# Hybrid mLSTM and stick-breaking layer on 8 cores: two turns moved on TensorE, and the state tiles' turned keys weighted by ScalarE instead of VectorE

**Profiler page.** The page is one execution under the profiler, slowest core; times in us unless marked ns, Lnnn a source line. Parts: engine busy times, 40 slices in busy tenths (PEclk is TensorE's granted clock), DMA queues, the critical chain, the costliest instruction groups (busy, mean ns, idle before and its releaser), DMA issues.

```text
span 244.4 us, 3568 instructions; the slowest of 8 cores (237.9 to 244.4 us)
## 1 busy us (share of the span) xinstructions
PE 230.4 (94%) x1445; PEld 203.6 (83%) x1445; DVE 170.7 (70%) x266; ACT 120.1 (49%) x167; POOL 2.9 (1%) x19
## 2 busy tenths in 40 slices
PE   7899999999899999999899998799999999999791
PEld 7678889999897998788688896689888889999681
DVE  0657552789896982568799800789998999789723
ACT  2657371486639719731732420645436555571322
POOL 4000000000000000000000000000000000000000
PEclk9999999998869999999999999999999999999997
DMA  5999849999504532003104119952236402924002
GB/s 118 322 328 324 272 146 241 324 318 339 205 13 172 206 86 46 0 0 113 62 0 131 44 21 324 223 206 78 94 121 225 172 0 20 381 118 174 0 0 86
DMA packets 12143, 36.99 MB, mean 151 GB/s; under 512 B 1248, under 2 KB 6368, under 8 KB 9824
## 3 DMA queue, kind: packets, MB, share of 16 engines
q1 hardware_dynamic: 11696, 36.48, 46.0%
q10 hardware_dynamic: 432, 0.29, 0.5%
HBM read 35.20 MB, written 0.52 MB: 146 GB/s over the span
## 4 chain that ended last, share of the span: by engine, by line
PE 59%; DVE 15%; DMA 12%; SPq 7%; ACT 4%; issue 2%; DVEq 0%; ACTq 0%
PE ps L532 42%; DMA nat<-in_x 8%; SPq L413 3%; DMA wraw<-in_w_in 3%; PE ps L896 3%; DVE wlo L1255 3%; PE ps L827 2%; SPq L394 2%; PE ps L766 2%; PE ps L770 1%; PE ps L741 1%; DVE mt L1302 1%; DVE v_s L1291 1%; PE ps L820 1%; ACT k_s L925 1%
## 5 line engine op out<-in xcount | busy, mean ns | idle before, releaser
L532 PE MATMUL ps<-whi,ht 128*128 128x256 f32 (+1 forms) x240 | 45.2, 339 | 0.0
L1255 DVE TENSOR_TENSOR wlo<-wraw,whi 128x2048 fp32r<-128x2048 f32 x15 | 34.3, 2285 | 13.1 <-ACT whi L925 12.7
L532 PEld LDWEIGHTS ps<-whi,ht 128*128 128x128 f32 x240 | 36.4, 190 | 5.2 <-issue 1.3
L925 ACT ACTIVATE whi<-wraw 128x2048 fp32r<-128x2048 f32 (+1 forms) x23 | 31.9, 1385 | 12.3 <-DMA wraw<-in_w_in 8.5
L532 PE MATMUL ps<-ht,whi 128*128 128x512 f32 x128 | 30.7, 392 | 2.5 <-ACT whi L925 2.5
L532 PEld LDWEIGHTS ps<-ht,whi 128*128 128x128 f32 x128 | 23.7, 188 | 7.6 <-issue 2.9
L532 PE MATMUL ps<-wlo,ht 128*128 128x256 f32 (+1 forms) x120 | 23.6, 339 | 0.0
L1412 DVE SCALAR_TENSOR_TENSOR k_m<-k_in,pt,k_m 128x512 f32<-128x512 f32 x24 | 18.0, 751 | 3.4 <-ACT k_m L925 2.8
L532 PEld LDWEIGHTS ps<-wlo,ht 128*128 128x128 f32 x120 | 18.4, 190 | 2.1 <-issue 0.2
L1234 DVE SCALAR_TENSOR_TENSOR ht<-x_raw,pt,ht 128x1024 fp32r<-128x1024 f32 (+1 forms) x10 | 10.7, 1070 | 12.2 <-ACT ht L925 12.0
L592 PE MATMUL ps<-ht,whi 128*128 128x512 f32 x64 | 16.9, 397 | 1.1 <-ACT whi L925 1.1
(11 more groups left out here) (261 smaller groups left out, 392.1 us busy)
## 6 DMA issues: line engine op xcount, KB each, us to landing
wraw<-in_w_in SPq DMA_DIRECT2D x12, 1024.0 KB, 6.4
nat<-in_x SPq DMA_DIRECT2D x4, 1024.0 KB, 9.9
x_raw<-in_x_t SPq DMA_DIRECT2D x6, 512.0 KB, 12.4
x_raw<-in_w_out SPq DMA_DIRECT2D x3, 1024.0 KB, 8.9
wraw<-in_w_mem_kv SPq DMA_DIRECT2D x2, 1024.0 KB, 14.4
braw<-in_w_in SPq DMA_DIRECT2D x2, 1024.0 KB, 6.9
x_raw<-in_x_t SPq DMA_DIRECT2D x4, 256.0 KB, 6.3
vraw<-in_w_in SPq DMA_DIRECT2D x1, 1024.0 KB, 18.1
```

Source lines behind the costliest of these rows:

```text
L532: last = pe.matmul(dst, stat(i, k), move(j, k), start=(n == 0), stop=(n == 3 * KT - 1))
L925: return act.activation(dst, src, f, **kwargs)
L1255: dve.tensor_tensor(lo, raw, hi.bitcast(F32), ALU.subtract).then_inc(w_lo, 1)
```

**Timings so far.**

- time, median of 3 runs: 245.8 us (245.12 to 246.02)
- profiled execution: its own time: 246.47 us
- profiled execution: span of the slowest core: 244.4 us (the cores: 237.9 to 244.4)
- TensorE matmuls busy: 230.4 us, 94%
- VectorE busy: 170.7 us, 70%
- ScalarE busy: 120.1 us, 49%
- chain that ended last: PE 59%, DVE 15%, DMA 12%, SP queue 7%, ACT 4%

**Task.**

```python
h = rmsnorm(x, g_pre)
u = h @ w_in                       # 1024 x 1024 by 1024 x 4104
q_m2, k_m2 = silu(causal_dwconv([q_m, k_m]))        # 4 taps
# mLSTM, 4 heads of 128:
C_new = decay[..., None, None] * C + jnp.einsum("bhs,bhsd,bhse->bhde", w_end, kb, vb)
n_new = decay[..., None] * n + jnp.einsum("bhs,bhsd->bhd", w_end, kb)
# stick-breaking attention, 4 heads of 64, for a block of 128 queries:
z = jnp.einsum("bthd,bshd->bhts", qb, kb) * scale
suffix = lax.cumsum(log_1m, axis=3, reverse=True) - log_1m
a = jnp.where(strict, jnp.exp(log_beta + suffix), 0.0)
out = jnp.einsum("bhts,bshd->bthd", a, vb)
# both, and a memory cross-attention, are normed, gated, joined:
x = x + rmsnorm(y @ w_out, g_post)
```

**Change tried.** Two turns move. On TensorE the second half of head 1 is turned right after the scores of head 2, where eight products of the value tile stood between them; on VectorE its copy goes ahead of the scan of head 2. And on TensorE the keys of tile 6 are turned right after those of tile 5, into bank 4, while tile 5 goes into bank 7, once the scores there are used (`sd_ready`); the remaining products of `z_m0` go behind both states. The weighting leaves VectorE: ScalarE makes it as four copies of 128 columns a tile, one a head, each scaled by a column of `cols`. Their places in ScalarE's order are in the diff.

```diff
+TURNED_IN = (4, 4, 4, 4, 4, 7, 4)
...
             sb_turn(1, 0)
             sb_scores(2)
-            values(4, KT, LOW)
             sb_turn(1, 1)
-            values(4, LOW)
+            values(4, KT)
             sb_values(0)
...
             def turn_keys(t):
-                if t:
-                    pe.wait_ge(kw_ready, t)
+                if t == 5:
+                    pe.wait_ge(sd_ready, 1)
+                elif t:
+                    pe.wait_ge(kw_ready, 5 if t == 6 else t)
                 for h in range(H):
-                    last = pe.transpose(bank(4, P, P * h), k_m[:, h, P * t:P * t + P], ident[:, :])
+                    last = pe.transpose(bank(TURNED_IN[t], P, P * h), k_m[:, h, P * t:P * t + P], ident[:, :])
                 last.then_inc(kt_done, 1)
...
             add_state(4)
             turn_keys(5)
+            turn_keys(6)
             columns_of("z_m", "z_m0", 0, OWN, KT, LOW)
             add_state(5)
-            turn_keys(6)
+            add_state(6)
             columns_of("z_m", "z_m0", 0, OWN, LOW)
-            add_state(6)
             columns_of("z_m", "z_m1", 1, OWN, 0, LOW)
...
+            def weighted_keys(t):
+                act.wait_ge(kt_done, t + 1)
+                if t >= 2:
+                    act.wait_ge(kv_done, t - 1)
+                for h in range(H):
+                    last = func(kw[:, t % 2, h, :], bank(TURNED_IN[t], P, P * h), ACT.Copy, scale=cols[:, t, h:h + 1])
+                last.then_inc(kw_ready, 1)
...
             conv_first("k", 0, 1)
             high_out(0)
             conv_sigmoid("k", 0, 1)
+            act.wait_ge(cols_ready, 1)
+            weighted_keys(0)
             conv_first("k", 1, 1)
+            weighted_keys(1)
             high_out(1)
             conv_sigmoid("k", 1, 1)
...
             conv_first("k", 2, 1)
+            weighted_keys(2)
             conv_sigmoid("k", 2, 1)
             high("z_m0")
             conv_first("k", 3, 1)
+            weighted_keys(3)
             conv_sigmoid("k", 3, 1)
             high("z_m1")
...
+            weighted_keys(4)
             high_out(2)
...
             func(two(ns[:, :, :]), two_banks(1), ACT.Copy).then_inc(ns_first, 1)
+            weighted_keys(5)
+            weighted_keys(6)
             high("out3")
...
             conv_scale("q", 1)
+            sb_turned(1, 1)
             sb_scan(2)
-            sb_turned(1, 1)
             sb_share(2)
...
-            def weighted_keys(t):
-                dve.wait_ge(kt_done, t + 1)
-                if t >= 2:
-                    dve.wait_ge(kv_done, t - 1)
-                dve.tensor_tensor(kw[:, t % 2, :, :], bank(4).rearrange("p (h e) -> p h e", h=H),
-                                  cols[:, t, :].unsqueeze(2).broadcast_to([P, H, P]), ALU.mult).then_inc(kw_ready, 1)
...
             conv_scale("k", 0, 1)
-            dve.wait_ge(cols_ready, 1)
-            weighted_keys(0)
             conv_taps("k", 0, 1)
             low_out(0)
             conv_scale("k", 1, 1)
             conv_gate("k", 0, 1)
-            weighted_keys(1)
...
-            weighted_keys(2)
...
-            weighted_keys(3)
...
-            weighted_keys(4)
             low("z_m1")
-            weighted_keys(5)
             dve.wait_ge(o_ready, 1)
             dve.tensor_tensor(o_sig[:, :], o_sig[:, :], g_row[:, 0:HALF], ALU.mult).then_inc(og_ready, 1)
-            weighted_keys(6)
```

**Effect.** The edit cost 2.2% of the run time.

| | before | after |
|---|---|---|
| time, median | 245.46 us (244.97 to 246.02, 4 runs) | 250.4 us (249.16 to 251.55, 4 runs) |
| ratio | | 1.022, 95% interval 1.017 to 1.027 |
| spans of the cores in the profiled execution | 237.9 to 244.4 us | 241.8 to 247.6 us |
| mean granted clock, median core of each die | 0.981 and 0.990 | 0.974 and 0.974 |

A forecast was written before the change was run, and what follows sets the result against it. TensorE was taken to bound the kernel where the change acts, VectorE and ScalarE only having to deliver in time. Terms -0.9 + 4.0 + 0.9 - 0.3 = +3.7 us on 245.8 gave 249.5 us, range 247.6 to 251.0.

The forecast's parts named there:

- The moved turn: Second half of head 1, copied before VectorE's scan of head 2: TensorE's 0.93 us wait goes, whole 0.9 us kept.
- The late first tile: First weighted tile behind ScalarE's panel copy and sigmoid: weighting about 1.5 us, state product near 194.6, about 4.0 us late.
- The pair of tiles 5 and 6: Late convolution: 3.0 us of ScalarE behind its copies of output panel and numerators, two more TensorE stalls, together 0.9 us.
- VectorE at the end: Closing sums: VectorE, freed of seven weightings, starts them as soon as TensorE delivers, which gives back 0.3 us.
- The rival: Late convolution: VectorE paces it, losing 4.8 us of weighting absorbs the stall; 244.9 us. Within 0.5%: 0.07; faster: 0.05.

**Why the prediction had the direction right and the size too small.**

The time rose from 245.46 to 250.4 us, ratio 1.022 (1.017 to 1.027). The prediction was 249.5 us, range 247.6 to 251.0, 3.7 us above its base; measured were 4.9 us by the medians, inside the range.

**The main cause.** The first of the seven tiles of weighted keys arrives late. ScalarE handles its queue in order, and in that order the weighting stands behind a 1.9 us copy of an output panel and behind a sigmoid that has to wait for VectorE's taps. The sigmoid is what binds: on all eight cores it started 0.6 us after the copy had ended, when the taps were done, so by the trace taking away the copy alone would have gained nothing. No run tried that. TensorE, which had no wait there on seven of eight cores (1.0 us on the eighth), stands 3.55 to 4.11 us, its granted clock falls to 0.5 in that idle time or, on two cores, 0.5 to 0.8 us after it, and stays there for about 3.4 us on four cores and 6.8 us on the four others. With only this one tile moved to ScalarE in that place, and the other six left on VectorE, the kernel took 250.84 us, ratio 1.024 (1.018 to 1.030). With the full change but this tile ahead of the first tap, the panel and the sigmoid, it took 244.8 us, ratio 0.998 (0.9945 to 1.0015). The place of one weighting in a queue makes the loss, not the move of the work.

**The moved turn, forecast at -0.9.** The second half of head 1 is turned and copied ahead of VectorE's scan, so that TensorE need not wait behind the scan. Right. TensorE's wait of 0.93 us went. With the moved turn alone the kernel took 244.24 us against 245.1, ratio 0.996 (0.993 to 0.999), and the full 1.0 us was still there at the first turn of keys on five of the eight cores, 86.9 us behind the memory heads' sums where it had been 87.9.

**The late first tile, forecast at +4.0.** Right in mechanism, and a little too large: the first state product (the products of the first weighted tile with the values) came 3.7 us later. The times that it read, 194.6 less 190.41, give 4.2 and not 4.0, and the rest is the price of the weighting. Four scaled copies of 128 columns, put at 1.5 us, took 1.12 to 1.15, since they overlap: one alone shows a median of 368 ns, and four in a row are done in 1.12 us. The Trainium skill, ScalarE: Activation LUTs, What ACT_TABLE_LOAD costs, has 186 ns and 0.833 ns a column for an activation, about 93 ns more for each pointer operand (here the column that scales), and about 93 ns of overlap between neighbours. As an estimate from that page, that is 386 ns for one and 1.27 us for four; the trace agrees for one (368 ns) and has four about an eighth shorter (1.12 us).

**What was left out: the clock.** The prediction priced the wait as time stood still and nothing more. This is the step that failed, and the larger of the two misses. Behind the wait, the stretch from the first to the second state product took 8.7 to 10.2 us on the eight cores where it had taken 7.2, with the same instructions, and eight products that had taken 1.06 us took 2.09. When the wait was filled with 14 products that nothing reads, the first state product came just as late on seven of eight cores, but the clock stayed at 1.00, the stretch took 7.4 us, and the kernel 248.57 us, ratio 1.014 (1.011 to 1.017). So 2.2 to 2.3 us is the clock and 3.6 to 3.7 the wait itself, together the 5.9 us by which the stretch from the first turn of keys to the turn of the late outputs grew (43.1 to 49.0). The Trainium skill, TensorE: Matmul & The Clock Gate, What's actually happening, says that the clock gate is set by how busy TensorE has been of late and that the slow state is the default, released by activity. The traces agree: 0.50 granted behind the idle 3.6 us, 1.00 where the same time was filled.

**The pair of tiles 5 and 6, weighted one right after the other and forecast at +0.9 for two stalls.** Wrong. The stretch from the second state product to the product of the queries with the finished state took 25.74 us on core 5, where it had taken 25.83. Two weightings in a row took 2.20 us, not 3.0, and ended in time for TensorE, or 0.34 us late on two cores. It is not free in every schedule: with TensorE's first wait filled, two cores waited 0.87 and 1.40 us there.

**VectorE at the end, forecast at -0.3 because its closing sums no longer stand behind its own queue.** About right: from the product with the state to the turn of the late outputs it took 7.55 us instead of 7.74, a gain of 0.2.

**The sum.** The forecast was -0.9 + 4.0 + 0.9 - 0.3 = +3.7. The distances give -1.0 + 3.7 + 2.2 - 0.1 - 0.2 = +4.6. The wrong +0.9 for the pair hid part of the missing 2.2 for the clock, so the total is closer than its terms, and that is luck.

**The rival, that VectorE paces the late convolution and its relief absorbs the stall.** It fell. After the first stall no median distance came out shorter by more than 0.2 us, though VectorE had 4.8 us less to weight.

**What a late tile hid.** With the first tile on time, TensorE met a new wait of about 0.95 us at the fourth tile, whose weighting stands behind a 1.9 us copy of a weight panel and a first tap of 0.8 us that follows it without a gap. In the changed kernel TensorE came 3.7 us and more later, so this wait did not show. It is what kept that kernel (ratio 0.998, interval 0.9945 to 1.0015) from the full gain of 0.995 that I expected: the stretch from the first turn of keys to the turn of the late outputs was 44.3 us, 1.2 above the 43.1 of before, and took back what the turn had gained.

**What to carry to other kernels.**

When work moves to an engine that seems half idle, list for each piece the time at which its user wants it and what stands ahead of it in the new queue. Shares of busy time do not show this: ScalarE at 49% delivered one piece of 1.1 us late, and that made the whole loss. Follow what stands ahead to its own wait as well: here the long copy did not bind, but the short sigmoid behind it, which waited for VectorE. When a wait of several microseconds appears on TensorE, add the stretch behind it at half clock to its price, here 1.5 to 3.0 us for 3.55 to 4.11 us of waiting. A wait of 1.39 us at the same place, on one core of the kernel with the moved turn alone, left the clock at 1.00. And one late piece can hide the next: mending the first shows a second wait, so look at each delivery against the schedule without the stall.

**What the hardware showed that I had not expected.**

An idle time of TensorE of nearly the same length (3.55 to 4.11 us) was followed by very different stretches at half clock on the eight cores of one execution: about 3.4 us on core 4 and three others, about 6.8 us on core 0 and three others, and none in between. The distance between the first two state products went with it: 8.7 to 9.0 us on the first four, 9.8 to 10.2 us on the others, for the same instructions. What decides which of the two a core gets stays open. Useless products in the idle time kept the clock and cost nothing (TensorE still had 0.37 us or more to wait behind them on every core). They made the kernel 0.8% faster than leaving TensorE idle (1.014 against 1.022 of before).
